# Hybrid attention block on 8 cores: scaled keys made a unit ahead, attention inverses and scalings at later places of the order

## The edit

In GLA the scaled keys of a unit get a step of their own ("kst") in VectorE's order: those of unit 0 ahead of the loop, those of unit i+1 in iteration i, before the mask of unit i. In attention the inverse (ScalarE) and the scaling (VectorE) of a block that ends with unit e, which both stood with PV of e in iteration e+2, become steps "rcp" in iteration e+3 and "scale" in iteration e+4. Among the projections of a head pair, the q_g or k_g projection (8 pieces) that stood behind q, k and v of a block now stands between q and k. The instructions themselves and their operands are the same.

```diff
--- before.py
+++ after.py
@@ -141,6 +141,7 @@
 def order_attention():
 
 
+
     units = attention_units()
     qkg = [(w, l, c) for c in range(NC4) for l in range(4) for w in ("qg", "kg")]
     out = []
@@ -150,7 +151,8 @@
         p, c, hh, k = units[u]
         return 0.6 + 0.6 if k == 2 * c + 1 else 1.0
 
-    for u in range(len(units) + 2):
+    ends = [v for v, (p, c, hh, k) in enumerate(units) if k == 2 * c + 1]
+    for u in range(len(units) + 5):
         if u < len(units):
             if u % UNITS == 0:
                 p = u // UNITS
@@ -160,15 +162,18 @@
                 mine = [qkg.pop(0) for _ in range(N_QKG[p])]
                 if p + 1 < 4:
                     for c in range(NC4):
-                        groups += [("q", p + 1, c), ("k", p + 1, c), ("v", p + 1, c)]
-                        groups += [mine.pop(0)]
+                        groups += [("q", p + 1, c), mine.pop(0), ("k", p + 1, c), ("v", p + 1, c)]
                 groups += mine
                 out += fill[done:]
                 fill, done, cost = [f for g in groups for f in group(g)], 0, 0.0
                 total = sum(weight(v) for v in range(u, u + UNITS))
             out.append(("S", u))
-        if u >= 2:
+        if u - 3 in ends:
+            out.append(("rcp", ends.index(u - 3)))
+        if 2 <= u < len(units) + 2:
             out.append(("PV", u - 2))
+        if u - 4 in ends:
+            out.append(("scale", ends.index(u - 4)))
         if u < len(units):
             cost += weight(u)
             until = min(len(fill), int(math.ceil(len(fill) * cost / total)))
@@ -197,12 +202,14 @@
     zg = [("zg", m, c) for c in range(NC4) for m in range(8)]
     zm = [("zm", m, c) for m in range(4) for c in range(NC4)]
     groups = zg + zm
-    out = groups[:4]
+    out = groups[:4] + [("kst", 0)]
     done = 4
     for i in range(2 * NT + 3):
         if done < len(groups):
             out.append(groups[done])
             done += 1
+        if i + 1 < 2 * NT - 2:
+            out.append(("kst", i + 1))
         if i < 2 * NT:
             out.append(("st0", i))
         if 0 <= i - 1 < 2 * NT:
@@ -353,6 +360,7 @@
     UN = attention_units()
     FRONT, ATTN, GATES, GLA, MERGE = order_front(), order_attention(), order_gates(), order_gla(), order_merge()
     NU = len(UN)
+    ENDS = [u for u, (p, c, hh, k) in enumerate(UN) if k == 2 * c + 1]
 
     def unit_n0(u):
         p, c, hh, k = UN[u]
@@ -822,7 +830,7 @@
                     evacuated(("v", p, kt // 4))
                     mm = engine.matmul(bank(b)[:, n0:512], lhsT=V[p % 2][:, kt, 64 * hh:64 * hh + 128], rhs=PT[u % NPT][:, m, n0:512], start=(kt == 0), stop=(kt == 4 * c + 3))
                 mm.then_inc(p_pv, 1)
-            else:
+            elif st[0] == "F":
                 piece(st[1], st[2])
 
 
@@ -991,7 +999,6 @@
                     e.wait_ge(*((g_lq, 3 * c) if j == 2 else (v_lkv, 2 * c)))
                 engine.activation(out=rtmp[i + 1], in_=rtmp[i], func=AF.Exp, scale=-0.5).then_inc(a_lrs, 1)
 
-        n_o = 0
         for st in ATTN:
             if st[0] == "S":
                 u = st[1]
@@ -1004,8 +1011,9 @@
                     e.wait_ge(v_lkv, 8)
                     e.wait_ge(g_lq, 12)
                 engine.activation(out=PT[u % NPT][:, :, n0:512], in_=bank2(b)[:, :, n0:512], func=AF.Exp, scale=SCALE).then_inc(B.drained[b], 1)
-            elif st[0] == "PV" and block_ends(st[1]):
-                u = st[1]
+            elif st[0] == "rcp":
+                n_o = st[1]
+                u = ENDS[n_o]
                 b = B.of["O", n_o][0]
                 slo = 64 if UN[u][2] == 0 else 0
                 k = n_o % 2
@@ -1020,7 +1028,6 @@
                 engine.activation(out=rc[k][slo:slo + 64, :], in_=bank(b)[slo:slo + 64, :], func=AF.Ln).then_inc(a_rln, 1)
                 e.wait_ge(a_rln, n_o + 1)
                 engine.activation(out=rc[k][slo:slo + 64, :], in_=rc[k][slo:slo + 64, :], func=AF.Exp, scale=-1.0).then_inc(a_rc, 1)
-                n_o += 1
 
 
         e.wait_ge(p_pv, NU)
@@ -1236,15 +1243,14 @@
                 else:
                     piece_done(key)
 
-        n_o = 0
         for st in ATTN:
-            if st[0] == "PV" and block_ends(st[1]):
-                p, c, hh, k2 = UN[st[1]]
+            if st[0] == "scale":
+                n_o = st[1]
+                p, c, hh, k2 = UN[ENDS[n_o]]
                 vlo, slo = (0, 64) if hh == 0 else (64, 0)
                 b = B.of["O", n_o][0]
                 e.wait_ge(a_rc, n_o + 1)
                 TT(out=oT[vlo:vlo + 64, p, c * 512:(c + 1) * 512], in0=bank(b)[vlo:vlo + 64, :], in1=rc[n_o % 2][slo:slo + 64, :], op=ALU.mult).then_inc(B.drained[b], 1)
-                n_o += 1
             elif st[0] == "F" and st[2] == PIECES[st[1][0]] - 1:
                 piece_done(st[1])
 
@@ -1278,16 +1284,17 @@
                 sl = oT[:, m, c * 512:(c + 1) * 512]
                 TT(out=sl, in0=sl, in1=zu[n_zm % 3], op=ALU.mult).then_inc(v_zm, 1)
                 n_zm += 1
-            elif st[0] == "st0":
+            elif st[0] == "kst":
                 u = st[1]
                 t, p = divmod(u, 2)
                 tb = slice(t * 128, (t + 1) * 128)
-                if t < NT - 1:
-                    e.wait_ge(a_dec, 4 * (t // 4) + 2 * p + 2)
-                    e.wait_ge(v_kmul, 4 * (t // 4) + 2 * p + 2)
-                    if u >= 2:
-                        filled(("kt", u - 2))
-                    TT(out=kstT[u % 2], in0=kgT[:, 2 * p:2 * p + 2, tb], in1=dec[:, 2 * p:2 * p + 2, t:t + 1].to_broadcast([128, 2, 128]), op=ALU.mult).then_inc(v_kst, 1)
+                e.wait_ge(a_dec, 4 * (t // 4) + 2 * p + 2)
+                e.wait_ge(v_kmul, 4 * (t // 4) + 2 * p + 2)
+                if u >= 2:
+                    filled(("kt", u - 2))
+                TT(out=kstT[u % 2], in0=kgT[:, 2 * p:2 * p + 2, tb], in1=dec[:, 2 * p:2 * p + 2, t:t + 1].to_broadcast([128, 2, 128]), op=ALU.mult).then_inc(v_kst, 1)
+            elif st[0] == "st0":
+                u = st[1]
                 b = filled(("A", u))
                 if u >= 2:
                     filled(("o", u - 2))
```

## The computation

```python
# branch 1: multi-head latent attention, 8 heads, causal
c_q, c_kv, k_r, z_mla, q_g, k_g, v_g, a_lr, z_gla, gate_mla, gate_gla = split(rmsnorm(x) @ w_in)
q = rmsnorm(c_q) @ w_uq          # 64 plain + 32 rotary channels a head
k, v = rmsnorm(c_kv) @ w_ukv     # rotary part of k shared by the heads
o_mla = softmax(causal(q @ k.T * 96**-0.5)) @ v
y_mla = (o_mla * silu(z_mla)) @ w_proj_mla
# branch 2: gated linear attention, 4 heads, in chunks; b = cumsum(log gate)
q_in, k_in, k_st = q_g * exp(b), k_g * exp(-b), k_g * exp(b_last - b)
o = (q_in @ k_in.T * causal) @ v_g + q_in @ state
state = exp(b_last) * state + k_st.T @ v_g
y_gla = (rmsnorm(o) * silu(z_gla)) @ w_proj_gla
# merge
out = rmsnorm(x + (sigmoid(gate_mla) * y_mla + sigmoid(gate_gla) * y_gla) @ w_out)
```

## Where the time went without the edit

| what | before |
|---|---|
| median of 3 runs | 836.08 us |
| profiled execution, span of the slowest core | 836.7 us |
| spans of the 8 cores | 829.6 to 836.7 us |
| granted TensorE clock, mean of each core | 0.977 to 0.982 |
| TensorE matmul busy | 740.1 us (88%) |
| VectorE busy | 406.7 us (49%) |
| ScalarE busy | 448.1 us (54%) |
| GpSimd busy | 111.6 us (13%) |
| scores of attention (L805), first and last start | 123.3 and 355.7 us |
| key transposes of GLA (L867), first and last start | 441.2 and 548.0 us |

### Profiler output for the unedited kernel

How to read it: one execution, slowest core, us unless ns; L and a number is a source line. 1 busy time by engine, 2 the same in 40 slices (tenths; PEclk the granted TensorE clock), 3 DMA queues, 4 the chain that set the end, 5 groups by cost and what they waited for, 6 DMA issues and landing times.

```text
span 836.7 us, 12488 instructions; the slowest of 8 cores (829.6 to 836.7 us)
## 1 busy us (share of the span) xinstructions
PE 740.1 (88%) x3888; PEld 357.1 (43%) x3888; DVE 406.7 (49%) x646; ACT 448.1 (54%) x814; POOL 111.6 (13%) x146
## 2 busy tenths in 40 slices
PE   1487886798989999999998888789999999999996
PEld 0334433344444444443335554444444444444442
DVE  5478765435434322156655666652222243333666
ACT  4567546678877888856666566542222211111443
POOL 3063332000000000000001222220600050000000
PEclk9789899999999999999999999999999999999998
DMA  9932707000000000060041000039641200000486
GB/s 170 203 108 86 108 13 125 1 1 14 1 14 1 1 2 1 1 101 0 1 65 38 1 1 2 1 55 211 107 77 31 41 10 1 1 1 1 157 292 256
DMA packets 31391, 48.10 MB, mean 57 GB/s; under 512 B 6608, under 2 KB 23888, under 8 KB 31328
## 3 DMA queue, kind: packets, MB, share of 16 engines
q0 software_dynamic: 22000, 19.47, 16.3%
q1 hardware_dynamic: 9328, 27.84, 10.9%
HBM read 56.80 MB, written 8.39 MB: 78 GB/s over the span
## 4 chain that ended last, share of the span: by engine, by line
PE 70%; DVE 9%; ACT 8%; issue 8%; DMA 3%; POOL 1%; DVEq 1%; ACTq 0%; POOLq 0%
PE psum L922 13%; PE psum L805 7%; PE psum L932 7%; PE psum L917 7%; PE psum L835 7%; PE psum L742 6%; PE psum L823 5%; PE psum L851 3%; PE psum L911 3%; PE psum L709 3%; DMA arena<-w_ukv 2%; PE psum L842 2%; DVE arena L1317 2%; ACT arena L1006 2%; PE psum L882 1%
## 5 line engine op out<-in xcount | busy, mean ns | idle before, releaser
L1006 ACT ACTIVATE arena<-psum 128x1024 bf16<-128x1024 f32 (+1 forms) x160 | 146.8, 934 | 47.6 <-PE psum L805 30.7
L1096 ACT ACTIVATE arena<-psum 128x512 f32<-128x512 f32 x64 | 38.2, 597 | 156.7 <-PE psum L922 156.7
L922 PE MATMUL psum<-arena 128*128 128x512 bf16 x512 | 121.0, 379 | 0.0
L805 PE MATMUL psum<-arena 96*128 96x512 bf16 (+1 forms) x320 | 90.3, 351 | 7.4 <-ACT arena L1006 6.7
L851 PE MATMUL psum<-arena 128*128 128x512 bf16 x384 | 90.1, 383 | 1.3 <-ACT arena L1062 1.3
L823 PE MATMUL psum<-arena 128*128 128x512 bf16 (+1 forms) x320 | 85.9, 350 | 0.0
L742 PE MATMUL psum<-arena 128*128 128x512 bf16 x256 | 74.9, 382 | 2.6 <-DVE arena L1176 2.5
L922 PEld LDWEIGHTS psum<-arena 128*128 128x128 bf16 x512 | 50.1, 98 | 60.4
L1246 DVE TENSOR_TENSOR arena<-psum,arena 64x512 bf16<-64x512 f32 x32 | 22.0, 689 | 88.6 <-ACT arena L1022 88.5
L917 PE MATMUL psum<-arena 128*128 128x512 bf16 x256 | 60.5, 379 | 0.0
L835 PE MATMUL psum<-arena 128*128 128x512 bf16 x256 | 58.2, 380 | 0.0
(11 more groups left out here) (146 smaller groups left out, 1139.6 us busy)
## 6 DMA issues: line engine op xcount, KB each, us to landing
arena<-x SPq DMA_DIRECT2D x32, 512.0 KB, 6.4
arena<-w_in POOLq DMA_DIRECT2D x11, 1024.0 KB, 11.3
out<-arena SPq DMA_DIRECT2D x16, 512.0 KB, 4.2
arena<-w_proj_gla POOLq DMA_DIRECT2D x2, 1024.0 KB, 15.8
arena<-w_out POOLq DMA_DIRECT2D x2, 1024.0 KB, 10.6
arena<-w_proj_mla POOLq DMA_DIRECT2D x1, 1024.0 KB, 12.7
arena<-w_in POOLq DMA_DIRECT2D x3, 256.0 KB, 16.8
arena<-arena SPq DMA_DIRECT2D x12, 64.0 KB, 2.4
```

The source lines that it names most:

```text
L805: mm = engine.matmul(bank(b + m)[:, n0:512], lhsT=Kall[0:96, i, kt * 128:(kt + 1) * 128], rhs=Qall[0:96, i, c * 512 + n0:(c + 1) * 512], s ...
L922: mm = engine.matmul(bank(b), lhsT=wg[:, kc, cols], rhs=hT[:, kc, sl], start=(kc == 0), stop=(kc == 7))
L1006: engine.activation(out=PT[u % NPT][:, :, n0:512], in_=bank2(b)[:, :, n0:512], func=AF.Exp, scale=SCALE).then_inc(B.drained[b], 1)
L1096: engine.activation(out=yt[n % 2], in_=bank(b), func=AF.Tanh, scale=0.5).then_inc(B.drained[b], 1)
```

## Expected

The prediction took TensorE to set the time in both changed stages. It subtracted 17 us for GLA and 9 us for attention: 836.1 - 17 - 9 = 810 us, range 803 to 819.

## Timing with the edit

The edit saved 5.1% of the run time.

The ratio to the kernel before is 0.9493, with a 95% interval of 0.9463 to 0.9524: faster by about 42 us (836.1 x 0.9493 = 793.7 us). Two of the four runs of the changed kernel, 824.10 and 921.26 us, were disturbed and stand outside this comparison, so the median of all four, 809.31 us, is not the kernel's time; the other two took 794.51 and 792.27 us.

The account below looks back on a forecast made before the run.

Parts of the forecast that it names:

- TensorE's own work is 3.68 - 0.57 = 3.11 us a unit: GLA: a 3.68 us unit less TensorE's 0.57 us idle before the key transposes leaves 3.11 us of work.
- 17 of the 18.6 us: GLA: scaled keys made a unit ahead recover 17 us of TensorE's 18.6 us over 27 waits for them.
- The 1.5 us that I set aside: GLA: some 1.5 us of the 18.6 us may come back as waits on a nearly full VectorE.
- 9 of the 12.1 us: Attention: the new order recovers 9 us of TensorE's 7.4 + 4.7 = 12.1 us of waits for projection evacuations.
- VectorE's work is at most 2.47 us a unit and fits: GLA: VectorE idles 1.21 us of a 3.68 us unit, so its work, at most 2.47 us, fits within 3.11 us.
- The wait shrinks to about 1.4 us, not to nothing: Attention: VectorE's wait for ScalarE's inverse before each scaling falls from 2.9 us to about 1.4 us.
- The projection between q and k separates bursts: Attention: the 8-piece projection placed between q and k separates bursts of evacuations; no size of its own.
- The case against: Attention: a later scaling keeps its accumulator bank, costing a unit at 32 blocks, 47 us, to 864 us; chance of slower 0.02.
- What follows should simply start earlier: Merge and output, after the two changed stages, start earlier, their weight loads with them; no size given.

## Looking back

### Why the prediction was wrong: right places, stops priced too low

The kernel became faster by about 42 us (ratio 0.9493, 0.9463 to 0.9524), where 26 us were forecast: 810 us, with a range of 803 to 819, against 793.7 us. The two stages were right, and so was what TensorE waits for in each. The sum was too small in both terms, 17 us for 25.4 and 9 us for 17.6.

**Main cause of the measured outcome.** VectorE walks its list of steps in order, and in two stages it made TensorE, which sets the time, wait for something that stood behind other work. In GLA that was the scaled keys: with them alone made a unit ahead, GLA went from 149.8 to 124.4 us and the kernel to 0.9692 of its time. In attention it was the scaling of a finished block, which waited for ScalarE's inverse with evacuations of projections behind it: with the scaling alone moved two units later, attention went from 233.9 to 220.0 us and the kernel to 0.982. The rest of attention's 17.6 us is the new order of the projections on top of the late scaling, 4.9 us, less 1.2 us that the later inverse cost: 13.9 + 4.9 - 1.2 = 17.6 us.

**"TensorE's own work is 3.68 - 0.57 = 3.11 us a unit": this step failed.** The prediction took the idle time that the profile's row shows before the key transposes, 0.57 us of a unit of 3.68 us, for the whole price of the stop. Without the stop the unit takes 2.83 us, so the stop cost 0.85 us. With the keys made 0.33 us earlier than before, ahead of the gating, 0.24 us of idle time stayed, and the unit took 3.35 us, 0.52 us above 2.83. Both times 0.28 us come on top of the row; at this place the addition did not depend on the length of the stop. The starts show where it sits. In a running stream the transposes start 0.11 us after the product before them and the next matmul 0.11 us after the transposes. With the stop the two distances were 0.84 and 0.24 us (473.71 to 474.55 to 474.79), 0.86 us more. The pair of matmuls ahead of the stop has a row of 0.28 us, though the next could have started after 0.11, so 0.17 us of the stop are booked as busy; the other 0.13 follow the transposes (the parts sum to 0.28 us but for rounding). A stop elsewhere can have the first part alone: in a late unit of the changed kernel a stop of 0.78 us behind the transposes (503.57 to 504.63, 1.06 us instead of 0.11) cost 0.95 us, 0.17 us above its row. The Trainium skill, Perfetto Trace Analysis, section "Tensor Engine Instruction (MATMUL, LD_WEIGHTS)", says that the end of a matmul in a profile is computed, not observed; the page of the profile says the same of its rows. The Trainium skill, TensorE: Matmul & The Clock Gate, section "Step-by-step: what each phase is for", has the draining of one matmul hidden under the next only while they follow each other. This case agrees: GLA's matmul rows sum to 127.36 us busy before and 118.61 us after, for the same matmuls; about 1.7 us of the difference is the clock (next paragraph). A bound by idle rows is therefore too low; start to start is the measure.

**"17 of the 18.6 us": a mean hid two kinds of stop.** The prediction took 17 of the 18.6 us that the key transposes waited in all. Of these 27 waits 25 were of 0.57 us (the first of 0.68) and two, the last, of 2.1 us, where the keys stood behind a gating that waited for ScalarE. The bridge: 25 x 0.85 = 21.3 us, the two long ones 2.40 us each from start to start (2.38 - 0.11 + 0.13) = 4.8 us, the clock that fell behind them 1.7 us, together 27.8 us. Some came back as TensorE's waits for VectorE's normalisation in four late units, 2.6 us by their rows (0.8 us the longest) and 3.2 us from start to start, where the kernel before had two such waits of 0.9 us from start to start: 2.4 us. That leaves 25.4 us, which is what the stage gained. The bridge is an estimate from single rows, so the agreement to the last digit is partly luck. The 1.5 us that I set aside for waits on a fuller VectorE were right in kind and too small.

**"9 of the 12.1 us" in attention: this step failed too.** The stage gained 17.6 us. The prediction took TensorE's waits for the v and k projections' banks (7.4 + 4.7 us) for all that the late scaling cost. These two rows fell by 5.4 and 4.7 us, 10.1 us together, near the 9 us forecast; what was left out is the rest. TensorE's idle time fell by 12.9 us, since smaller rows went as well: another 1.0 us of the k projections, 2.1 of the 2.5 us of the q_g and k_g projections, and 3.2 of the 6.7 us that the scores waited for exponentials, which I never priced, less a new wait of 3.6 us for accumulator banks. Busy time fell by another 4.7 us, of which about 3.4 us is the clock: behind a stop of 2.84 us and behind two of 0.40 and 1.38 us close together (TensorE was busy 0.38 us of 3 in the first stretch and 1.35 us of 3 in the second) the granted clock was 0.59 and 0.58 over the next 3 us and 0.85 over the 3 us after, that is partly 1.2 GHz. With the stops gone it stays at 1.00. The remaining 1.3 us of busy time I did not resolve; the tails of stops, as in GLA, would be of that kind, but no run measured them in this stage.

**"VectorE's work is at most 2.47 us a unit and fits": right.** After the change a unit of 2.83 us has 0.36 us in which VectorE is idle before its state update, so it works 2.47 us.

**"The wait shrinks to about 1.4 us, not to nothing": right.** VectorE's wait before the scalings was 48.9 us over 30 scalings, 1.6 us each, instead of 2.9.

**"The projection between q and k separates bursts": right only together with the late scaling.** Alone it gave 0.9991 (0.9973 to 1.001), nothing. With the scaling late, attention took 216.3 us with it and 221.2 us without it, 4.9 us. Alone it only moved TensorE's waits for evacuations from one projection to another (15.8 us before, 17.9 us with it). The prediction saw the two as one item.

**The later inverse: no gain.** With inverse and scaling both moved by one unit, so that they stay side by side, attention took 232.8 us of 233.9. With both late, but the projections in their old order, it took 221.2 us, and with the scaling alone late 220.0 us. There the later inverse cost 1.2 us. The prediction gave it no price of its own. Whether it costs anything in the changed kernel, where the projections are spread, was not tried.

**The case against (a later scaling keeps its accumulator bank, 864 us): the mechanism exists and is small.** Four PV matmuls waited 3.6 us in all for a scaling to free an accumulator bank, where the prediction's case against had one unit at each of 32 blocks, 47 us.

**"What follows should simply start earlier": right.** Gates, merge and output took 73.7, 193.4 and 62.6 us before and after.

### What to carry to other kernels

Price a stop of TensorE from start to start of its matmuls against the same pair in a running stream, and add what the granted clock shows behind them; the idle time in the row was two thirds of the price here (0.57 of 0.85 us). When an engine works in order, look for its operation that waits long for another engine and ask what stands behind it: moving VectorE's scaling two units away from ScalarE's inverse gave 13.9 us without changing an instruction. And split a row of many waits by length before multiplying its mean, as the two longest may have another cause.

### What the runs showed of the hardware that I had not expected

- Each stop of TensorE ahead of the key transposes, whether its row has 0.24 or 0.57 us, took 0.28 us more than its row. A stop of 0.78 us behind them took 0.17 us more.
- A stop of 2.84 us was followed by a lower granted clock: 0.59 in the next 3 us and 0.85 in the 3 after, about 1.7 us lost, beside the stop itself. Stops of 0.40 and 1.38 us within 2.5 us were followed by the same (0.58, 0.85), while a single stop of 2.69 us left the clock at 1.00. So the length of the stop alone did not tell. In GLA a stop of 2.10 us left it at 1.00; after a second, of 2.11 us, 5 us later, it was 0.85 over 545 to 550 us and 0.81 over 550 to 555 us, 1.7 us lost. The 25 shorter stops in the same stage left it at 1.00. The Trainium skill, TensorE: Matmul & The Clock Gate, section "What's actually happening", names the two levels, 1.2 and 2.4 GHz, between which this mix lies.
- Which stops lower the clock differs between cores of one execution. In attention before the change it fell twice on core 0 and three times on core 4 (0.83 and 0.60, 0.67 and 0.76, 0.57 and 0.86 over stretches of 3 us; an estimated 5.1 us against 3.4 us lost), with the same order of work and 233.9 and 233.8 us of stage.
- In the kernels before and after, the stages behind the front repeat on eight cores to within 0.7 us, while the front alone varies by 7 us between cores of one run (116.2 to 123.3 us before) and so decides which core is the slowest.
